# Stick-breaking attention by pairs of heads, its mask by TensorE, and the first query weights requested earlier

**Profiler page.** How to read it: one execution, slowest core, us unless ns; L and a number is a source line. 1 busy time by engine, 2 the same in 40 slices (tenths; PEclk the granted TensorE clock), 3 DMA queues, 4 the chain that set the end, 5 groups by cost and what they waited for, 6 DMA issues and landing times.

```text
span 1517.1 us, 20596 instructions
## 1 busy us (share of the span) xinstructions
PE 1364.3 (90%) x7648; PEld 1026.5 (68%) x7648; DVE 1025.8 (68%) x1830; ACT 503.1 (33%) x848; POOL 587.3 (39%) x630
## 2 busy tenths in 40 slices
PE   8899898788877777877798899999999989999998
PEld 7788896244422222322243499999999986899998
DVE  5997799958575767777544577777876376544454
ACT  2222213121111212221212274544335676444442
POOL 1420174777777777777777200122220002000000
PEclk9999999999989999999999999999999998999999
DMA  9866598999999999999999757688973430345540
GB/s 384 313 234 234 222 419 336 419 420 413 418 421 419 419 420 419 420 420 420 419 419 420 293 215 274 221 320 313 320 270 125 167 136 32 125 167 190 183 166 28
DMA packets 114078, 454.16 MB, mean 299 GB/s; under 512 B 12048, under 2 KB 29600, under 8 KB 100816
## 3 DMA queue, kind: packets, MB, share of 16 engines
q0 software_dynamic: 81616, 297.84, 48.9%
q1 hardware_dynamic: 32384, 155.31, 27.9%
HBM read 452.06 MB, written 1.05 MB: 299 GB/s over the span
## 4 chain that ended last, share of the span: by engine, by line
PE 49%; DMA 20%; DVE 11%; POOL 10%; issue 7%; ACT 1%; SPq 1%; DVEq 0%; POOLq 0%; ACTq 0%
PE psum L2265 16%; POOL arena L543 10%; DMA arena<-u_d,arena 10%; PE psum L1875 9%; PE psum L2279 8%; DMA arena<-v_d,arena 7%; DVE arena L1408 4%; PE psum L1818 3%; PE psum L2156 2%; PE psum L1906 2%; DMA arena<-w_ada 1%; PE psum L1933 1%; PE psum L2105 1%; PE psum L2013 1%; PE psum L1815 1%
## 5 line engine op out<-in xcount | busy, mean ns | idle before, releaser
L2156 PE MATMUL psum<-arena 128*128 128x512 f32 x952 | 472.4, 623 | 116.1 <-DMA arena<-v_d,arena 114.1
L1408 DVE CUSTOM_DVE_ANT_0 arena<-arena,psum 128x1024 f32<-128x1024 f32 x256 | 306.6, 1220 | 176.7 <-DMA arena<-u_d,arena 175.9
L2156 PEld LDWEIGHTS psum<-arena 128*128 128x128 f32 x952 | 164.9, 191 | 384.5 <-DMA arena<-v_d,arena 256.6
L543 POOL DMA_INDIRECT arena<-u_d,arena x256 | 241.9, 945 | 128.4 <-issue 50.4
L543 POOL DMA_INDIRECT arena<-v_d,arena x256 | 243.9, 953 | 78.1 <-issue 75.1
L1067 DVE TENSOR_TENSOR wlo<-ring,whi 128x2048 fp32r<-128x2048 f32 x69 | 158.2, 2292 | 86.4 <-ACT whi L611 86.4
L778 ACT ACTIVATE arena<-ident,arena 128x128 f32<-128x128 f32 x238 | 89.5, 397 | 354.3 <-PE psum L2156 318.9
L2265 PE MATMUL psum<-xh,whi 128*128 128x256 f32 x704 | 202.1, 287 | 1.6 <-DVE xl L1061 1.4
L2265 PE MATMUL psum<-xl,whi 128*128 128x256 f32 x704 | 199.2, 283 | 0.0
L2265 PE MATMUL psum<-xh,wlo 128*128 128x256 f32 x704 | 199.1, 283 | 0.0
L611 ACT ACTIVATE whi<-ring 128x2048 fp32r<-128x2048 f32 x69 | 131.3, 1902 | 23.7 <-PE psum L1875 18.9
(11 more groups left out here) (310 smaller groups left out, 2289.9 us busy)
## 6 DMA issues: line engine op xcount, KB each, us to landing
ring<-w_ffn SPq DMA_DIRECT2D x44, 1536.0 KB, 6.8
second<-w_ada POOLq DMA_DIRECT2D x64, 384.0 KB, 5.9
arena<-w_ada SPq DMA_DIRECT2D x50, 384.0 KB, 7.6
ring<-w_inproj SPq DMA_DIRECT2D x14, 1024.0 KB, 8.6
ring<-w_qkv SPq DMA_DIRECT2D x12, 1024.0 KB, 4.9
ring<-w_l0in SPq DMA_DIRECT2D x10, 1024.0 KB, 5.9
ring<-w_peerq SPq DMA_DIRECT2D x6, 1024.0 KB, 8.3
sq<-w_ada SPq DMA_DIRECT2D x14, 384.0 KB, 8.0
```

What stands on the lines that cost most here:

```text
L543: g.indirect_dma_start(S["rows"][:, p % GRING, :], None, u_d if kind == "u" else v_d, bass.IndirectOffsetOnAxis(S["idx"][:, n // SLOTS, n ...
L1408: v.tensor_tensor_reduce(row, row, xrow[n // SLOTS], 1.0, 0.0, ALU.mult, ALU.add, S["act"][:, n // SLOTS, n % SLOTS:n % SLOTS + 1]).then_i ...
L2156: ins = t.matmul(vacc[tt][:, at], S["diag"][:, c % DIAGS, :], row[:, at], start=(n % SLOTS == 0), stop=(n == LAST_PE[tt]))
```

**Timings so far.**

- median of 3 runs: 1515.4 us (1512.99 to 1517.32)
- the profiled execution: 1518.93 us, span 1517.1 us
- mean granted clock of TensorE: 0.988
- busy share of the span: TensorE 90%, weight loads 68%, VectorE 68%, ScalarE 33%, GpSimd 39%
- chain that ended last, by engine: TensorE 49%, DMA 20%, VectorE 11%, GpSimd 10%, issue 7%
- DMA: 454.16 MB, mean 299 GB/s

**Reference program.**

```python
# layer 1, for each head and each block of 128 queries
z = jnp.einsum('bhqd,bhkd->bhqk', qb, kb) * scale
strict = k_pos < q_pos
log_keep = jnp.where(strict, jax.nn.log_sigmoid(-z), 0.0)
prefix = jnp.cumsum(log_keep, axis=-1)
after = prefix[..., -1:] - prefix
w = jnp.where(strict, jnp.exp(jax.nn.log_sigmoid(z) + after), 0.0)
out = jnp.einsum('bhqk,bhkd->bhqd', w, vb)

# the expert layer of the first block
qp = (xb @ wq).reshape(PEER_TOKEN_BLOCK, PEER_HEADS, 2, PEER_DKEY // 2)
s = jnp.einsum('thcd,hcnd->thcn', qp, subkeys)
```

**Modification.** Two heads go through each instruction of ScalarE and VectorE, as 2 x 384 elements over two banks. The mask goes into the scores: two matmuls of the identity with a matrix that holds 0 where a key counts and -1e30 elsewhere close the accumulation of each bank, so that the product with the mask on VectorE and the one on GpSimd are gone. GpSimd prepares that matrix once, and ScalarE copies it and the identity to f32r. The sum over later keys has one pair of banks, the values one bank for the first six pairs, and each part of the first output unit runs inside the loop. The scores of pair 1 go between the halves of the last unit of qkv, and eight matmuls whose result is not used follow the scores in the first two rounds. In the expert layer the request for query unit 0 stands between those for the last two output units, units 0 and 1 change places, and the gather of row 11 waits for both query units, where before row 11 waited for the first and row 13 for the second.

```diff
 def load_query(j):                       # SyncE
+    if j == 0:
+        sp.wait_ge(at_s, 6)
+    elif j == 1:
+        sp.wait_ge(rec_row, 2)
...
                     if g == 16:
                         load_ada(ADA_LATE + 6)
+                        load_query(0)
             load_ada(ADA_OPS)
-            for j in range(UNITS["peerq"]):
...
+            for j in range(1, UNITS["peerq"]):
+                load_query(j)
...
-            return arena[:, 11264 + 2048 * j:13312 + 2048 * j] if j < 2 else slot(QUERY_AS[j], 0, 2048)
+            return arena[:, 13312 - 2048 * j:15360 - 2048 * j] if j < 2 else slot(QUERY_AS[j], 0, 2048)
...
-                if p in (11, 13):            # GpSimd, the gathers
-                    pool.wait_ge(unit_done, UNIT0["peerq"] + (p - 11) // 2 + 1)
+                if p == 11:
+                    pool.wait_ge(unit_done, UNIT0["peerq"] + 2)
...
-            for h in range(SBH):             # GpSimd, the mask
-                pool.wait_ge(z_w, h + 1)
...
-                g.tensor_tensor(w, w, m, ALU.mult).then_inc(z_wm, 1)
+            m = S["sbmask"][:, 1, 0:P]
+            g.tensor_scalar(m, m, -NEG, NEG, ALU.mult, ALU.add).then_inc(z_neg, 1)
...
+            def z_first(pr):                 # ScalarE
+                act.wait_ge(z_ps, pr + 1)
+                z = S[f"za{pr % 2}"]
+                seq.mark(a.activation(z, z_bank(pr), ACT.Abs))
                 seq.wait()
+                if pr >= 4:
+                    z_copy(pr - 4)
+                seq.mark(a.activation(z, z, ACT.Exp, scale=-1.0))
                 seq.wait()
+                a.activation(z, z, ACT.Ln, bias=col("one")).then_inc(z_ln, 1)
...
-            for h in range(1, SBH + 3):
...
+            for i in range(2, SBH // 2):
+                z_first(i)
+                z_second(i - 2)
+                if i == 3:
                     split(UNIT0["l1out"] + 1)
+            z_second(6)
+            z_copy(4)
+            z_second(7)
+            for i in range(5, SBH // 2):
+                z_copy(i)
...
+            def z_first(pr):                 # VectorE
+                z, sp = z_bank(pr), S[f"za{pr % 2}"]
+                dve.wait_ge(z_ln, pr + 1)
+                v.scalar_tensor_tensor(sp, z, 0.0, sp, ALU.max, ALU.add).then_inc(z_sp, 1)
+                dve.wait_ge(z_sp, pr + 1)
+                if pr >= 3:
+                    dve.wait_ge(z_w, pr - 2)
+                v.scalar_tensor_tensor(S[f"zl{pr % 3}"], z, 1.0, sp, ALU.mult, ALU.subtract).then_inc(z_ls, 1)
+            def z_second(pr):
+                dve.wait_ge(z_af, pr + 1)
+                dve.wait_ge(z_ls, pr + 1)
+                to = S[f"zl{pr % 3}"]
+                v.tensor_tensor(to, to, z_sum, ALU.subtract).then_inc(z_arg, 1)
...
+            def z_scores(pr):                # TensorE
...
+                at = [bank[2 + 2 * (pr % 2) + c] for c in range(2)]
+                for c0, q0 in ((0, 0), (P, P)):
+                    for c in range(2):
+                        q, k = (S[n][64 * c:64 * c + 64, pr, :] for n in ("qT", "kT"))
+                        t.matmul(at[c][:, 2 * c0:2 * c0 + T - q0], k[:, c0:c0 + P], q[:, q0:T], start=(c0 == 0), stop=False,
+                                 skip_group_check=True)
+                for c in range(2):
+                    for c0 in (0, T):
+                        ins = t.matmul(at[c][:, c0:c0 + P], r32(S["eye"]), r32(S["strict"]), start=False, stop=True,
+                                       skip_group_check=True)
+                ins.then_inc(z_ps, 1)
...
+            for pr in range(SBH // 2):
+                z_after(pr)
+                if pr + 2 < SBH // 2:
+                    z_scores(pr + 2)
+                if pr < 2:
+                    for i in range(8):
+                        t.matmul(bank[0][:, 0:T], r32(xh[:, i, 0:P]), r32(xh[:, i, :]), start=True, stop=True,
+                                 skip_group_check=True)
+                if pr >= 2:
+                    z_value(pr - 2)
+                if pr >= 4:
+                    first_out((pr - 4,))
+            first_out((4,))
+            z_value(6)
+            first_out((5,))
+            z_value(7)
             first_out((6, 7))
```

More of the change, by code:

```diff
@@ L95 @@
 QK_ORDER = (0, 4, 1, 5, 2, 6, 3, 7)
+Z_OUT = (1, 1, 1, 1, 1, 1, 2, 4)
 LEVELS = [128, 64, 32, 16, 8, 4, 2, 1]
@@ L235, in build @@
         place(0, [("qT", (8, 256)), ("kT", (8, 256))] +
-                 [(f"{n}{i}", (384,)) for n in ("az", "ez", "lz", "sp", "lk", "ls", "wz") for i in (0, 1)] +
+                 [(n, (2, 384)) for n in ("za0", "za1", "zl0", "zl1", "zl2", "zw0", "zw1")] +
                  [("spare", (2048,)), ("tri", (128,)), ("blk", (128,)), ("sbmask", (2, 384))], second)
@@ L244, in build, with z_bank, z_mix @@
         S["cat0l"] = S["oTl"] = S["yl"]
+        def z_bank(pr):
+            at = 1024 + 1024 * (pr % 2)
+            return psum[:, at:at + 1024].rearrange("p (c x) -> p c x", c=2)[:, :, 0:384]
+        z_sum = psum[:, 3072:4096].rearrange("p (c x) -> p c x", c=2)[:, :, 0:384]
+        def z_mix(pr):
+            return bank[Z_OUT[pr]][:, 0:T]
+        S["strict"], S["eye"] = S["yh"][:, 7, 0:P], S["yh"][:, 7, P:2 * P]
         def r32(ap):
@@ L304, in build @@
         qk_hi, qk_lo = sem("qk_hi"), sem("qk_lo")
-        qk_sum, qk_ln, qk_rs, qk_ready, z_ps, z_ln, z_sp, z_ls, z_lk, z_af, z_arg, z_w, z_wm, z_o, z_out = (sem(n) for n in (
-            "qk_sum", "qk_ln", "qk_rs", "qk_ready", "z_ps", "z_ln", "z_sp", "z_ls", "z_lk", "z_af", "z_arg", "z_w", "z_wm",
+        qk_sum, qk_ln, qk_rs, qk_ready, z_ps, z_ln, z_sp, z_ls, z_neg, z_mask, z_af, z_arg, z_w, z_o, z_out = (sem(n) for n in (
+            "qk_sum", "qk_ln", "qk_rs", "qk_ready", "z_ps", "z_ln", "z_sp", "z_ls", "z_neg", "z_mask", "z_af", "z_arg", "z_w",
             "z_o", "z_out"))
@@ L440, in wait_slot, with load_query @@
                 sp.wait_ge(unit_done, it * 4 + (b + 1))
+            def load_query(j):
+                if j == 0:
+                    sp.wait_ge(at_s, 6)
+                elif j == 1:
+                    sp.wait_ge(rec_row, 2)
+                elif j < 6:
+                    sp.wait_ge(unit_done, UNIT0["outproj"] + j - 1)
+                else:
+                    sp.wait_ge(unit_done, UNIT0["peerq"] + j - 3)
+                s = QUERY_AS[j] % RING
+                sp.wait_ge(landed[s], 16 * (QUERY_AS[j] // RING))
+                sp.dma_start(query_weights(j), w_d["peerq"][j]).then_inc(landed[s], 16)
             sp.dma_start(cols[:, :], cols_d).then_inc(x_in, 16)
@@ L565, in _ @@
             pool.wait_ge(late_in, 64)
-            for h in range(SBH):
-                pool.wait_ge(z_w, h + 1)
-                w = S[f"wz{h % 2}"].rearrange("p (c q) -> p c q", c=3)[:, 0:3:2, :]
-                m = S["sbmask"][:, 1, :].rearrange("p (c q) -> p c q", c=3)[:, 0:3:2, :]
-                g.tensor_tensor(w, w, m, ALU.mult).then_inc(z_wm, 1)
+            m = S["sbmask"][:, 1, 0:P]
+            g.tensor_scalar(m, m, -NEG, NEG, ALU.mult, ALU.add).then_inc(z_neg, 1)
         @block.scalar
@@ L987, in _ @@
             qk_log(7)
+            act.wait_ge(z_neg, 1)
+            a.activation(r32(S["strict"]), S["sbmask"][:, 1, 0:P], ACT.Copy)
+            a.activation(r32(S["eye"]), ident[:, :], ACT.Copy).then_inc(z_mask, 1)
             for c in range(2):
@@ L998, in value_out @@
                 read_unit(G0 + 8 + c, ACT.Copy, S["vrow"][:, :, 256 * c:256 * c + 256])
[L1000 to L1004, removed]
+            def z_first(pr):
+                act.wait_ge(z_ps, pr + 1)
+                z = S[f"za{pr % 2}"]
+                seq.mark(a.activation(z, z_bank(pr), ACT.Abs))
                 seq.wait()
-                seq.mark(a.activation(S[f"ez{b}"], S[f"az{b}"], ACT.Exp, scale=-1.0))
+                if pr >= 4:
+                    z_copy(pr - 4)
+                seq.mark(a.activation(z, z, ACT.Exp, scale=-1.0))
@@ L1018, in z_copy @@
+            def z_second(pr):
+                act.wait_ge(z_arg, pr + 1)
+                if pr >= 2:
+                    act.wait_ge(z_o, pr - 1)
+                a.activation(S[f"zw{pr % 2}"], S[f"zl{pr % 3}"], ACT.Exp).then_inc(z_w, 1)
             def z_copy(pr):
-                act.wait_ge(z_o, 2 * pr + 2)
-                a.activation(r32(S["oTh"][:, pr, :]), bank[6 + pr % 2][:, 0:256], ACT.Copy).then_inc(z_out, 1)
+                act.wait_ge(z_o, pr + 1)
+                a.activation(r32(S["oTh"][:, pr, :]), z_mix(pr), ACT.Copy).then_inc(z_out, 1)
@@ L1021, in _ @@
             value_out(2)
             z_first(0)
+            split(UNIT0["l1out"])
             z_first(1)
-            split(UNIT0["l1out"])
             value_out(3)
-            for h in range(1, SBH + 3):
[L1027 to L1031, removed]
-                    split(UNIT0["l1out"] + 1)
-                if h >= 3 and h % 2 == 1 and (h - 3) // 2 < 8:
-                    z_copy((h - 3) // 2)
+            for i in range(2, SBH // 2):
+                z_first(i)
```

(89 more changed lines are left out.)

**After the run.** Faster: a run takes 1.1% less time than it did.

The changed kernel takes 1498.47 us as the median of 4 runs (1497.61 to 1501.11), the kernel before 1516.36 us in the runs beside it (1512.99 to 1519.77). The ratio is 0.9891 with a 95% interval from 0.9867 to 0.9914: 13 to 20 us less. The profiled execution after took 1497.92 us, the one before 1518.93 us.

What follows compares the result with a forecast made beforehand. TensorE was taken to bind layer 1's attention after the change. 14 us less there and 3 us from the earlier query weights make 17 us, with 1 to 2 held back: 1500 us, range 1491 to 1509.

Steps and rivals of the forecast that it cites:

- 14 for the attention: Layer 1's attention, last qkv unit to second output unit: 46 us in place of 59.7, so 14 us less.
- 3 for the query weights: First query projection: earlier request removes its 4.2 us weight wait, gathers start sooner; counted as 3 us with DMA backlogged.
- 1 to 2 us held back: Kept back from the 17 us sum for a fall of the clock and waits between weight splits and pairs.
- TensorE would bind: Layer 1's attention: with VectorE and ScalarE instructions halved and GpSimd out of the loop, TensorE sets the pace.
- 4.6 us of work a pair: TensorE in attention: scores, running sums and values 4.8 us, mask about 0.25, less some overlap; eight pairs 37 us.
- a ring of running sum, addition and next head: Attention before: waits run round TensorE's running sum, VectorE's addition and its next head, with gaps in TensorE.
- allowance for overlap: Attention: overlap between two heads' matmuls gives back some of 4.8 us plus about 0.25 for the mask, leaving 4.6.
- the whole 59.7 us of the stage before: Baseline, last qkv unit to second output unit, little DMA; TensorE at 0.52 of its clock for 10.6 us.
- The predicted end: Attention stage after: pairs 37 us, fillers 2, first output unit some 6 minus waits filled, tail about 2; 46 us.
- The way to the other side: Attention: TensorE waits keep clock at 0.52; 41 us of matmuls take 79, kernel about 1535 us; chance of slower 0.03.

**Why the prediction was right.**

1500 us was predicted, with a gain of 17 us summed from the profile, 14 for the attention and 3 for the query weights, and 1 to 2 us held back; 1498.5 us was measured. That TensorE would bind was right. That the number came so close is in part luck: errors in the terms cancelled.

**The main cause.** The gain comes from two heads going through each step of the attention together, and most of it, some 10 us, is work that TensorE no longer has. With the attention's part of the change alone the kernel took 1502.2 us against 1514.3 us (ratio 0.9919, interval 0.9894 to 0.9945). Putting the mask back on VectorE and GpSimd (1499.4 us), leaving out the fillers, which are the matmuls whose result is not used (1499.6 us), taking the two heads in turn on TensorE instead of alternating (1497.3 us), and taking back VectorE's order of softplus and addition (1496.5 us) or that order and ScalarE's lag, by which its last Exp comes two pairs behind its first stage (1500.6 us), all left the time within some 2 us of 1498.5. VectorE's new order on single heads made the kernel slower by 1.1%. What all the kernels that kept the gain have in common is the pairs, and with them TensorE's order of steps, its use of the banks and the first output unit's parts inside the loop, which no run took back. Those three can change waits; as the next paragraph shows, most of the gain is not waits.

**Why pairs help: TensorE's own time.** The prediction said that TensorE would bind, with 4.6 us of work a pair, the mask included. It does: after, a whole round of the chain lies on TensorE, and in the stage it is busy for 39.2 of 41.6 us. The sizes were off on both sides. A pair's values take 0.80 us, where the prediction counted 0.80 for each head; its scores take 0.85; its running sums 1.75 to 1.99, not 2.3, since the wide part takes 0.43 us for the second head, where after a wait it takes 0.67 to 0.70 us; its mask takes 0.59, not 0.25. That is 4.0 to 4.2 us, plus 0.9 for the output unit in the later rounds. In the chain before, one head's running sum took 1.16 us (0.70 + 0.22 + 0.24) and its values 0.80 (0.58 + 0.22). With the kernel before held at full clock by fillers, TensorE was busy for 52.8 of the stage's 56.0 us. Taking off the fillers (about 3.8 us there, 2.0 after), TensorE's work in the stage falls from 49.0 to 37.2 us; 2.0 us of that only moved into the qkv projection, with two pairs' scores and masks. Some 10 of the 12 us are TensorE's busy time. The time without such work, idle or under fillers, falls from 7.0 to 4.4 us, and that is the rest.

Before, too, TensorE was close to its limit, then, and the prediction's picture of a ring of running sum, addition and next head, with gaps in TensorE between, was only half true: other heads' scores and values filled most of them. Why the second head costs TensorE so little is read from the traces, and the kernel before has a comparison of its own: the scores of its first two heads stand next to each other and took 0.86 us for both, while the scores of one head by itself took 0.85 us, with no wait in either. The prediction took its scores from the row of two neighbours and doubled the values of a single head; its allowance for overlap, about 0.45 us a pair, was too small for the same effect in the values. No run kept the pairs and moved the two heads' matmuls apart, and none put single heads next to each other throughout, so what half as many instructions on ScalarE and VectorE are worth alone is not shown. The Trainium skill ("TensorE: Matmul & The Clock Gate", Part 3: Packing small matmuls) says that small matmuls placed on different row or column tiles of the array run concurrently. The scores here contract over 64 partitions and the values write 64, a different half for each head, and 0.80 us for two heads where one took 0.80 agrees.

**The clock.** The prediction counted the whole 59.7 us of the stage before, of which 10.6 us stood at 0.52 of the clock, the lower level of 1.2 GHz. Fillers in the kernel before removed the stretch (56.0 us, clock 1.00) and left the median where it was (1514.8 against 1514.3 us, ratio 0.9996, interval 0.9983 to 1.0009). So the stretch was a property of the profiled execution, at 1518.9 us one of the slower, more than of the kernel, and the baseline was about 4 us too long. The predicted end was too long as well, by about 2.4 us: 46 us, against 41.6 and the 2.0 that moved ahead of the stage. Between the two, the predicted 14 us for the attention became 12. The median of the kernel before differs between sets of runs: it was 1514.3 us in this set and 1516.4 us in the one beside the whole change, and that is why the 17.9 us measured there are more than the sum of the two parts, 12.1 and 3.7 us. How much of this is the clock is not shown.

**The query weights.** The prediction took 3 us for the removed wait of 4.2 us, as the gather of row 11, into a place that the query weights leave, now waits for both query units. The wait is gone, and the last gather started 5.8 us earlier in the two traces; with the attention's part alone it started 0.4 us earlier. The query part alone measured 3 to 9 us (1508.9 against 1516.6 us, ratio 0.9958, interval 0.9939 to 0.9978), and the difference between the whole change and the attention alone is 3.7 us. After the change the gathers wait once for a query unit, for 1.6 us, as they did before, so that the later release of row 11 cost nothing visible. This term was too small, by one to a few us.

**The way to the other side** was TensorE falling to half clock for the whole stage. After, the clock was 1.00 there. Without the fillers the profiled execution showed 5 us at 0.50, and the median stayed.

**What to carry to other kernels.**

When small matmuls leave half of the array's rows or columns unused, put the two halves' work side by side: the gain here was TensorE's own time, even where the chain of waits showed other engines in turn. Before software stages are reordered, follow the ring through every engine that holds them: VectorE's new order was harmless with pairs and a lag of two on ScalarE, and closed a ring through both engines with single heads and a lag of one. A stretch at a lower clock in one profiled execution should be set against the spread of the other executions before it is counted as a loss of the kernel.

**What the runs showed of the hardware.**

- Two heads' values next to each other took 0.80 us alternating and 0.81 us one after the other; a single head's took 0.80 us. Two heads' scores took 0.86 us next to each other in the kernel before, and a single head's 0.85 us. The order inside the pair did not matter.
- The wide part of a running sum (256 columns over the whole array, two records in the trace) took 0.43 us behind another running sum and 0.63 us directly behind matmuls on half of the array, without a wait in either case.
- The granted clock fell in work that followed a wait: with the fillers left out, TensorE waited 2.4 us for VectorE's addition, and in the next 5 us, in which it was busy throughout, the clock was 0.50. This was the longest of four executions, which took from 1496.4 to 1502.6 us; the others have no profile.
- VectorE took 0.554 us for 384 elements and 0.957 us for 768 in the same form. The pair saves 0.15 us of the 1.11 us that two heads took. The Trainium skill ("VectorE: DVE Perf Modes", The TRN2 errata) gives an f32 tensor_tensor a cost per instruction of a fixed part and one part per element, (N + 151)/0.96 ns for N elements; that makes 0.557 and 0.957 us, and the trace agrees.
